# Encoder block with routed experts: gate and up weights split in two parts, and attention by pairs of heads

**Trace summary.** The page is one execution under the profiler, slowest core; times in us unless marked ns, Lnnn a source line. Parts: engine busy times, 40 slices in busy tenths (PEclk is TensorE's granted clock), DMA queues, the critical chain, the costliest instruction groups (busy, mean ns, idle before and its releaser), DMA issues.

```text
span 1338.9 us, 16963 instructions
## 1 busy us (share of the span) xinstructions
PE 1255.9 (94%) x5168; PEld 773.6 (58%) x5169; DVE 591.1 (44%) x1386; ACT 408.7 (31%) x591; POOL 502.6 (38%) x438
## 2 busy tenths in 40 slices
PE   6898989999999999999999999999999999999993
PEld 4676766666888787445555454555555455545541
DVE  6778766666234333553323333333333333333320
ACT  4333335444323222012222222222222222222220
POOL 5335321000033310035445454555555555535542
PEclk9999989999999999999999999999999999989997
DMA  5211210000222236169989898999999899989983
GB/s 192 99 63 63 95 47 1 1 1 1 95 87 105 67 129 264 51 233 320 307 289 327 303 323 284 332 335 339 332 329 325 303 336 332 321 277 330 329 292 89
DMA packets 56293, 279.52 MB, mean 209 GB/s; under 512 B 6554, under 2 KB 6682, under 8 KB 31258
## 3 DMA queue, kind: packets, MB, share of 16 engines
q1 hardware_dynamic: 44922, 243.17, 47.9%
q0 software_dynamic: 11328, 35.79, 12.1%
HBM read 257.57 MB, written 25.69 MB: 212 GB/s over the span
## 4 chain that ended last, share of the span: by engine, by line
PE 75%; DMA 12%; DVE 8%; issue 1%; ACT 1%; SPq 1%; POOL 0%; POOLq 0%
PE banks L1669 28%; DMA ring<-in_we_down 11%; PE banks L1515 5%; PE banks L1517 5%; PE banks L1516 5%; PE banks L1580 4%; PE banks L1769 4%; PE banks L1771 4%; PE banks L1770 3%; PE banks L1486 3%; PE banks L1547 3%; PE banks L1559 2%; DVE w_low L454 2%; DVE work L921 1%; PE banks L1542 1%
## 5 line engine op out<-in xcount | busy, mean ns | idle before, releaser
L1669 PE MATMUL banks<-ring,xT 128*96 128x512 f32 x1024 | 461.0, 604 | 17.6 <-DMA ring<-in_we_down 17.5
L1669 PEld LDWEIGHTS banks<-ring,xT 128*96 128x96 f32 x1024 | 166.2, 167 | 265.6 <-issue 245.2
L1429 POOL DMA_INDIRECT sum_rows<-pairs,work x64 | 138.0, 2157 | 117.5 <-issue 117.5
L454 POOL TENSOR_TENSOR down_low<-ring,down_high 128x1024 fp32r<-128x1024 f32 x63 | 175.5, 2786 | 0.0
L1515 PE MATMUL banks<-w_high,x_high 128*128 128x512 f32 x384 | 155.0, 404 | 9.8 <-DVE w_low L454 7.7
L1517 PE MATMUL banks<-w_high,x_low 128*128 128x512 f32 x384 | 151.7, 395 | 0.0
L1516 PE MATMUL banks<-w_low,x_high 128*128 128x512 f32 x384 | 151.5, 395 | 0.0
L454 POOL TENSOR_TENSOR w_low<-ring,w_high 128x512 fp32r<-128x512 f32 x44 | 67.2, 1549 | 216.3 <-ACT w_high L451 216.0
L790 ACT ACTIVATE xT<-banks 96x256 f32<-96x256 f32 (+1 forms) x68 | 25.8, 380 | 397.8 <-PE banks L1669 397.8
L1141 DVE TENSOR_TENSOR xT<-xT,banks 96x256 f32<-96x256 f32 (+1 forms) x68 | 28.4, 417 | 264.8 <-ACT xT L790 264.8
L1206 DVE TENSOR_TENSOR xT<-banks,small 128x384 f32<-128x384 f32 x128 | 65.4, 553 | 159.5 <-PE banks L1486 159.5
(11 more groups left out here) (170 smaller groups left out, 1529.0 us busy)
## 6 DMA issues: line engine op xcount, KB each, us to landing
ring<-in_we_gate SPq DMA_DIRECT2D x64, 1024.0 KB, 5.4
ring<-in_we_up SPq DMA_DIRECT2D x64, 1024.0 KB, 7.5
ring<-in_we_down SPq DMA_DIRECT2D x64, 1024.0 KB, 10.8
ring<-in_w_in SPq DMA_DIRECT2D x10, 2048.0 KB, 9.5
ring<-in_w_out SPq DMA_DIRECT2D x2, 2048.0 KB, 11.0
xs<-in_x SPq DMA_DIRECT2D x4, 512.0 KB, 5.6
ring<-in_w_branch_b SPq DMA_DIRECT2D x2, 1024.0 KB, 5.0
xn_rows<-prob SPq DMA_DIRECT2D x4, 512.0 KB, 5.3
```

The lines of the kernel that those rows point to most:

```text
L454: return eng.tensor_tensor(dst, src, high.bitcast(F32), ALU.subtract)
L1429: move_rows(ex, lambda rows: nc.gpsimd.indirect_dma_start(out=sum_rows[:, :], out_offset=bass.IndirectOffsetOnAxis(ap=dst_b[0:rows, ex.buf ...
L1669: ins = mm(bank(2)[0:m].rearrange("p (s f) -> p s f", s=2), lhs(k), w[:, :, k, :], start=(k == 0), stop=(k == K - 1))
```

**Starting point.**

| | before |
|---|---|
| TensorE matmul busy | 1255.9 us (94%) |
| VectorE busy | 591.1 us (44%) |
| ScalarE busy | 408.7 us (31%) |
| GpSimd busy | 502.6 us (38%) |
| DMA moved | 279.52 MB; expert weights 64 x 3 x 1024 KB |
| DMA queues' packets, share of 16 engines' span | 47.9% (hardware) + 12.1% (indirect) |
| attention, window 200 to 320 us | TensorE 120 of 120 us busy, VectorE 75.1, ScalarE 57.4 |
| expert loop: start of the scaling of the first and the 63rd expert's rows | 594.79 and 1312.77 us: 718.0 us for 62 turns, 11.58 each |
| start of two float32r matmuls of 512 columns behind each other | 908.03 and 908.26 us |
| VectorE low part of 128x512 while GpSimd makes low parts too (L454, window 330 to 470 us) | 1306 ns each |

**Task.**

```python
def reference(x, ...):
    xn = rms_norm(h, norm1_g); proj = xn @ w_in
    # mixer A: 4 head slots x 3 groups, dilated windows, softmax over the three groups' keys together
    ya = dilated_attention(qa, ka, va)
    # mixer B: 8 query heads, 2 key/value heads, softmax over all 512 keys
    yb = gqa_attention(qb, kb, vb)
    merged = sigmoid(g_A) * (ya @ w_branch_a) + sigmoid(g_B) * (yb @ w_branch_b)
    h = h + merged @ w_out
    xf = rms_norm(h, norm2_g)
    # 64 experts of width 256, each token goes to 8 of them; and one shared expert
    for e in range(64):
        rows = tokens_of(e)
        hb = silu(xf[rows] @ we_gate[e]) * (xf[rows] @ we_up[e])     # 1024 -> 256
        out[rows] += weight[rows, e] * (hb @ we_down[e])             # 256 -> 1024
    return h + out + shared(xf)
```

**Change tried.** Two things at once. In the expert loop the gate and up product is now split like the down product: ScalarE casts the weights (three pieces) and the gathered rows to high parts, VectorE makes the low part of 7 of 8 blocks and of the rows, GpSimd of the last block, and TensorE takes three float32r products for each block (24 matmuls of 512 columns where there were 8 of float32). The low parts of the weights have a ring of their own and the high parts two buffers; the gain of the second norm is applied before the rows are stored instead of after the gather; the load of gate and up waits for the gate and up product of three experts before, that of down comes later by itself; the order of scatter and gather on GpSimd is changed. In attention a unit is a pair of heads: the scores of the two are issued alternately from partitions 0 to 63 and 64 to 127 into two banks, and the products with the values alternately into partitions 0 to 63 and 64 to 127 of one bank; there are two buffers where there were three. Left out of the diff are the layouts of the tiles, semaphores and the prologue.

```diff
     def __init__(self, c, i=None):
-        self.c, self.i, self.buf = c, i, c % 3
-        self.n = c if i is None else 3 * i + c
-        self.third = c // 3 if i is None else i + c // 3
+        self.c, self.i, self.buf, self.half = c, i, c % 3, c % 2
+        self.n = c if i is None else TURNS * i + c
+        self.third = c // 3 if i is None else TURNS // 3 * i + c // 3
...
-            eng.wait_ge(ring_loaded[n % NSLOT], per_slot[n % NSLOT])
+            waiter.wait_ge(fd_high_ready, ex.n + 1)
+            s = expert_slot(ex)
+            low_of(eng, ffn_parts(s, low_t)[1][:, c, :], ffn_parts(s)[1][:, c, :], fd_high[:, c, :]).then_inc(done, 1)
+
+        GU_PARTS = ((K_DVE, K), (0, 3), (3, K_DVE))
+
+        def split_gate_up_low(eng, waiter, ex, part, done):
+
+            waiter.wait_ge(gu_high_ready, 3 * ex.n + part + 1)
+            s, ks = expert_slot(ex), slice(*GU_PARTS[part])
+            low_of(eng, ffn_parts(s, low_t)[0][:, :, ks, :], ffn_parts(s)[0][:, :, ks, :],
+                   gu_high[ex.half][:, :, ks, :]).then_inc(done, 1)
...
-        UNITS = []
-        for r in range(T * HA):
-            t, h = divmod(r, HA)
-            UNITS += [("A", t, h), ("B", t, 2 * h), ("B", t, 2 * h + 1)]
+        UNITS = [(br, t, h) for t in range(T)
+                 for br, h in (("A", 0), ("B", 0), ("B", 2), ("B", 4), ("A", 2), ("B", 6))]
         NU = len(UNITS)
+        SCORES = [(n, part) for n, (br, t, h) in enumerate(UNITS) for part in range(2 if br == "A" else 1)]
+        FIRST = [SCORES.index((n, 0)) for n in range(NU)]
+        WIDE = [768 if br == "A" else HALF for br, t, h in UNITS]
...
-            def load_ffn(n, gate, up, down):
+                    sp.dma_start(mask_t[:, :], a["masks"]).then_inc(second_loaded, 16)
+
+            def load_gate_up(n, gate, up):
                 w = slot(n)
-                load(n, w[:, 0:K * FF], gate.rearrange("(p k) f -> p (k f)", k=K))
-                load(n, w[:, K * FF:2 * K * FF], up.rearrange("(p k) f -> p (k f)", k=K))
-                load(n, w[:, 2 * K * FF:], down.rearrange("(p c) d -> p (c d)", c=2))
+                for i, src in enumerate((gate, up)):
+                    sp.dma_start(w[:, i * K * FF:(i + 1) * K * FF], src.rearrange("(p k) f -> p (k f)", k=K)
+                                 ).then_inc(gu_loaded[n % NSLOT], 16)
+
+            def load_down(n, down):
+                sp.dma_start(slot(n)[:, 2 * K * FF:], down.rearrange("(p c) d -> p (c d)", c=2)
+                             ).then_inc(fd_loaded[n % NSLOT], 16)
...
+            def refill(ex):
+                sp.wait_ge(gu_done, ex.n + (T - 2))
+                expert_gate_up(ex)
+                if ex.i is not None or ex.c > NSLOT:
+                    before = Expert(ex.c - 1, ex.i)
+                    sp.wait_ge(down_done, ex.n + (T - 3))
+                    expert_down(before)
+
+            refill(Expert(3))
             with sp.Fori(0, LOOPS) as i:
-                for j in range(3):
-                    ex = Expert(LOOP0 + j, i)
-                    load_expert(ex, down_done, ex.n + (T - 2))
+                for j in range(TURNS):
+                    refill(Expert(LOOP0 + j, i))
             for c in range(LAST0, E):
-                load_expert(Expert(c), down_done, c + T - 2)
+                refill(Expert(c))
+            sp.wait_ge(down_done, E - 1 + (T - 2))
+            expert_down(Expert(E - 1))
...
 
             for n in range(NU + 1):
-                if n == 3:
+                if n == 2:
                     act_e.wait_ge(chunk_loaded, 16 * (L_GATE + 1))
-                if 3 <= n < 3 + K:
-                    high_piece(L_GATE, n - 3)
+                if 2 <= n < 2 + K:
+                    high_piece(L_GATE, n - 2)
                 if n < NU:
-                    a_unit, i = n % 3 == 0, n % 3
+                    i, w = n % 2, WIDE[n]
                     act_e.wait_ge(max_ready, n + 1)
-                    wait_for(act_e, probs_turned, n - 2)
-                    nc.scalar.activation(prob[i], prob[i] if a_unit else bank(1 + i), ACT.Exp, bias=neg_max[i],
-                                         accum_out=den[i]).then_inc(probs_ready, 1)
+                    wait_for(act_e, probs_turned, n - 1)
+                    for j in range(2):
+                        part = prob[i][:, j * w:(j + 1) * w]
+                        ins = nc.scalar.activation(part, part if UNITS[n][0] == "A" else bank(2 * (FIRST[n] % 2) + j),
+                                                   ACT.Exp, bias=neg_max[i][:, j:j + 1],
+                                                   accum_out=den[i][:, j:j + 1])
+                    ins.then_inc(probs_ready, 1)
                 if n >= 1:
                     m = n - 1
                     act_e.wait_ge(probs_turned, m + 1)
-                    wait_for(act_e, pv_done, m - 2)
-                    nc.scalar.copy(probT[m % 3][:, 0:4, :],
-                                   bank(5 if m % 3 == 2 else 4).rearrange("p (j q) -> p j q", q=P)
-                                   ).then_inc(probT_act, 1)
+                    wait_for(act_e, pv_done, m - 1)
+                    for j in range(2):
+                        ins = nc.scalar.copy(probT[m % 2][j][:, 0:WIDE[m] // P, :], bank(4, WIDE[m], j * WIDE[m]).rearrange(
+                            "p (j q) -> p j q", q=P))
+                    ins.then_inc(probT_ready, 1)
...
@@ -811,33 +869,61 @@
 
             def split_down_high(ex):
 
-
-                wait_expert(act_e, ex)
-                if isinstance(ex.n, int) and ex.n == 0:
-                    act_e.wait_ge(gu_done, T)
+                wait_down(act_e, ex)
+                if ex.i is not None or ex.c:
+                    act_e.wait_ge(down_done, ex.n + T)
+                high_of(nc.scalar, fd_high, ffn_parts(expert_slot(ex))[1]).then_inc(fd_high_ready, 1)
+
+            def split_gate_up_high(ex):
+
+                wait_gate_up(act_e, ex)
+                if isinstance(ex.n, int) and ex.n == 1:
+                    act_e.wait_ge(stream_stored, 16 * T)
                 else:
-                    act_e.wait_ge(down_done, ex.n + T)
-                _, w = ffn_parts(expert_slot(ex))
-                high_of(nc.scalar, down_high, w).then_inc(down_high_ready, 1)
-
+                    act_e.wait_ge(gu_done, ex.n + (T - 1 if ex.i is not None or ex.c else T))
+                w = ffn_parts(expert_slot(ex))[0]
+                for ks in GU_PARTS:
+                    high_of(nc.scalar, gu_high[ex.half][:, :, slice(*ks), :], w[:, :, slice(*ks), :]
+                            ).then_inc(gu_high_ready, 1)
+
+            def rows_to_high(ex):
+
+                act_e.wait_ge(g_turned, ex.n + 1)
+                act_e.wait_ge(gu_done, T if isinstance(ex.n, int) and ex.n < 2 else ex.n + (T - 1))
+                high_of(nc.scalar, rows_high[ex.half],
+                        bank2(0).rearrange("p (j q) -> p j q", q=P)[:, :, 0:CAP]).then_inc(rows_high_ready, 1)
+
+            def hidden_to_high(ex):
+
+                act_e.wait_ge(hid_turned, ex.n + (T + 1))
+                act_e.wait_ge(down_done, ex.n + T)
+                high_of(nc.scalar, hid_high[:, :, 0:CAP],
+                        bank(3, FF).rearrange("p (c q) -> p c q", q=P)[:, :, 0:CAP]).then_inc(hid_high_ready, 1)
+
+            split_gate_up_high(Expert(0))
+            rows_to_high(Expert(0))
+            rows_to_high(Expert(1))
+            split_down_high(Expert(0))
+            split_gate_up_high(Expert(1))
             silu(T)
-            split_down_high(Expert(0))
+
+            def turn(ex):
+                if ex.i is not None or ex.c + 1 < E:
+                    rows_to_high(ex.next(1))
+                hidden_to_high(ex.next(-1))
+                if ex.i is not None or ex.c + 1 < E:
+                    split_gate_up_high(ex.next(1))
+                silu(ex.n + T)
+                scale_rows(ex.next(-1))
+                if ex.i is not None or ex.c < E - 1:
+                    split_down_high(ex)
             for c in range(1, LOOP0):
-                silu(T + c)
-                scale_rows(Expert(c - 1))
-                if c < E - 1:
-                    split_down_high(Expert(c))
+                turn(Expert(c))
             with act_e.Fori(0, LOOPS) as i:
-                for j in range(3):
-                    ex = Expert(LOOP0 + j, i)
-                    silu(ex.n + T)
-                    scale_rows(ex.next(-1))
-                    split_down_high(ex)
+                for j in range(TURNS):
+                    turn(Expert(LOOP0 + j, i))
             for c in range(LAST0, E):
-                silu(T + c)
-                scale_rows(Expert(c - 1))
-                if c < E - 1:
-                    split_down_high(Expert(c))
+                turn(Expert(c))
...
 
 
             for n in range(NU + 3):
-                if 5 <= n < 5 + K and n % 2:
-                    split_low(nc.vector, v, L_GATE, [n - 5], w_low_dve)
+                if 3 <= n < 3 + K and n % 2:
```

(272 more changed lines are left out.)

161 lines of the change are left out of this document (84 added, 77 removed).

**Outcome.** The kernel now needs 1.5% more time.

The changed kernel takes 1361.18 us (median of 4, 1360.0 to 1362.78) against 1343.77 us before in the same series: ratio 1.015, interval 1.010 to 1.019. It is slower, by 1.5%, and outside the predicted range.

The account below looks back on a forecast made before the run. TensorE was taken to bound attention and, with DMA busy 0.96 of the time, the expert loop. Sum: 1339 - 32 (attention) - 20 (turns) + 5 (first experts) = 1292 us, 80% range 1255 to 1340.

Parts of the forecast that it names:

- attention -32 us: Attention by pairs of heads: 109 us for all instead of 148, part of it given back, so minus 32 us.
- the 62 turns -20 us: Expert loop: 11.25 us a turn against the mean of 11.58, the earlier refill absorbing some DMA waits; minus 20 us.
- the first expert +5 us: Start of the expert loop: the first experts' splits have nothing to hide behind and cost about 5 us.
- VectorE's 8.5 us would be "stretched": Expert loop: 3.5 more low parts at 1.23 us make VectorE about 8.5 us busy, stretched where GpSimd makes low parts beside it.
- the way to the other side: Expert loop: VectorE and GpSimd hold each other up, 12.4 us a turn, 1369 us with attention's 25; slower given 0.12.
- GpSimd's sequence at 11.0 us: Expert loop: GpSimd's sequence goes from 9.4 us to 11.0, by half a low part more at 2.79 for a whole.
- TensorE's part: Expert loop: gate and up take 5.5 us instead of 7.03, TensorE's turn falls from 11.16 to about 9.6, not the bound.
- the floor of 10.7 us for DMA: Expert loop: DMA's packets fill 0.96 of a turn of 11.16 us, which leaves a floor of 10.7 us.
- 3.8 us for a B pair and 6 for an A pair: Attention: time per pair of B or A heads; a B pair needs about 3.1 us of TensorE, and some waits show.

**Why the prediction was wrong.**

The prediction summed three terms: attention -32 us, the 62 turns -20 us (11.25 us instead of 11.58), the first expert +5 us. Measured in the profiled executions: -21, +31 and +12. The forecast was 1292 us with a range up to 1340; the measured 1361 us is on the other side of the time before.

**The main cause of the loss is that VectorE and GpSimd shut each other out over their operands in SBUF.** The change gave VectorE 3.5 low parts more a turn and GpSimd half a one more. VectorE's low part of 1536 columns takes 1.75 us alone and took 5.66 us on average in the changed kernel, because GpSimd's own low parts (2.85 and 1.72 us) run beside it; in turn GpSimd's copy of a single column took 2.14 us instead of 0.62, until VectorE had ended. So VectorE was busy 94 of 100 us and GpSimd's sequence had no slack either; a turn took 12.08 us. Without the standing still, VectorE's work in a turn would be about 7.4 us (11.3 less 5.66 - 1.75) and GpSimd's about 10.5 (12.05 less 2.14 - 0.62); both are estimates. With all low parts of the experts' weights on VectorE and none on GpSimd, which is more work for VectorE, its busy time fell from 11.3 to 9.1 us a turn, the turn to 10.28 us and the kernel to 1249.88 us, 7.3% faster than before the change (interval 6.8 to 7.8%). With only the last gate/up block's low part moved from GpSimd to VectorE, 512 columns that now came first took 3.50 us and the 1536 behind them 1.75: it is the place beside GpSimd that costs, not the form. With GpSimd filling its tiles with zeros instead of reading operands, VectorE's instruction took 1.76 us; with GpSimd copying one operand it still stood still for the length of the copies and took 2.73 us on average. And what VectorE reads matters as well: beside GpSimd's low parts, 128x512 with both operands in SBUF took 1.77 us and with one of them in PSUM 0.68.

The Trainium skill, "SBUF — State Buffer", section "Who interferes with whom", says that a DVE (VectorE) instruction with two SBUF inputs contends with a GpSimd instruction that reads SBUF, not with one that only writes it. It also says that the shared ports are an exclusive lock, and that the order of issue decides who blocks. On who shuts out whom the runs agree: 5.66 us beside two-operand work, 2.73 us beside copies, 1.76 us with fills, and GpSimd's copy held to 913.07 us by a VectorE instruction that ended at 913.04. On the order they don't: VectorE's instruction is shown from 907.98 us on, and GpSimd's next low part, shown from 909.70 us, still went ahead of it. It was so in 56 of the 60 turns from 600 us on: VectorE's start is shown over 0.5 us before that of GpSimd's second low part, and VectorE ended 1.6 us after that one's end (median). Here the measurement decides. Starts on GpSimd are rough in the records, so what the order is decided by stays open.

**The step that failed** is the sentence that VectorE's 8.5 us would be "stretched" where GpSimd works beside it. The profile before showed 1306 ns for half a low part in the projections, where GpSimd makes low parts too, twice its price alone; it was read as a surcharge, and no number went into the sum. Read as exclusion it gives: VectorE 8.5 us plus GpSimd's 4.2 us (1.5 low parts at 2.79) = 12.7 us, an estimate of the worst case, against 12.08 measured. That the two are so close is partly luck, as VectorE's own work was nearer 7.4 us than 8.5. The prediction named this as the way to the other side, with 12.4 us a turn and 1369 us, and gave it 0.12. It also put GpSimd's sequence at 11.0 us (its terms, 9.4 and half of 2.79, give 10.8) in a turn of 11.25, so GpSimd had next to no room for waiting, and the 1.5 us that its copy waited for VectorE could only lengthen the turn.

**Right: TensorE's part.** In a turn the 24 gate and up matmuls took 5.6 us at full clock (904.0 to 909.6), against 7.03 before and 5.5 predicted. In every second turn, part of which ran at half clock, they took 6.9 (1012.6 to 1019.5). TensorE stopped being the bound, as said.

**Wrong: the floor of 10.7 us for DMA.** It was taken from a busy share of 0.96 of 11.16 us. That is the usual turn in the trace of before and not, as the prediction says, a number of the table, which has the mean of 11.58. With all low parts on VectorE a turn took 10.28 us at 355 GB/s and a share of 1.02. This error had no effect on the outcome.

**A second cost of work on GpSimd,** smaller and seen only once the first was gone: the low part that TensorE waits for stands behind a scatter, which waits for the one before to land (9.7 us after issue). With GpSimd filling zeros, putting the fill that TensorE waits for ahead of the scatter took the mean turn from 11.11 to 10.70 us (single runs), and TensorE's wait there was gone. In the changed kernel itself the scatter never waited for that (1.83 us ahead of it, as without any wait), so it isn't a cause of the loss. But the version with all low parts on VectorE also takes GpSimd off TensorE's path and frees GpSimd of 4.6 us a turn. How much of its 111 us (1361 to 1250) comes from that and how much from the end of the exclusion wasn't separated: the fills shorten GpSimd's instructions as well.

**Attention: right mechanism, gain too large.** The two halves of TensorE's array do work at the same time: four records of score matmuls took 1.13 us where two had taken 1.12, sixteen products with the values 1.09 us where eight had. With the attention alone changed the kernel took 1332 us against 1348, ratio 0.989 (0.983 to 0.996). The term of 32 us measured 21, and what was mis-sized in it is the waiting that comes in place of the work: TensorE, busy all 50 us from 200 to 250 us before, was busy 37.5 of them after, with 30.7 us idle over the stage ahead of the turning of probabilities. The group of the changed kernel (busy us, mean ns, idle before and its releasers):

```profile
L1670 PE MATMUL banks<-misc,prob 128*128 128x128 f32 x224 | 31.8, 291 | 30.7 <-DVE prob L1071 30.0 <-ACT ring L807 0.6
```

A stretch of six units, four B pairs and two A pairs, took 31.1 us (239.47 to 270.55 us, between score products of A), where the prediction's 3.8 us for a B pair and 6 for an A pair would have given 27.2. In it TensorE waited 7.9 us in four waits for scaled probabilities, and from 254 to 258 us it was granted 0.57 of the clock. That the chain from the maximum over the exponential to the scaled probabilities shows because there are two buffers instead of three is likely and not shown; no run has pairs with three buffers.

The Trainium skill, "TensorE: Matmul & The Clock Gate", section "The mechanism", says that matmuls of different row groups of the array overlap, starting about 4 ns apart. Here the two score products of a pair, which come from partitions 0 to 63 and 64 to 127, start mostly 6 or 7 ns apart, and so do two products with the values, which differ in their output partitions.

**The first expert: 12 us instead of 5.** TensorE stood idle 11.04 us ahead of the turning of hidden rows that precedes the second gate and up product. That isn't the length of the splits but mostly a wait: the second buffer of high parts is filled only after tiles have been stored (the kernel has ScalarE wait for that DMA), ScalarE waited 9.9 us, and the first expert's SiLU stands behind it in ScalarE's queue:

```profile
567.64 3.79 ACT L481 CAST gate_up_high<-ring 128x512 fp32r<-128x512 f32 x3 [9.88 <-DMA sum_rows<-xs]
```

**What to carry to other kernels.**

Before giving VectorE and GpSimd elementwise work side by side, look in the trace for an instruction of VectorE that costs more while GpSimd works than alone; if there is one with both operands in SBUF, add its time and that of GpSimd's instructions that read SBUF as one resource. In this kernel work that GpSimd does at 2.8 us and VectorE at 1.2 was better done by VectorE alone, though VectorE looked full. And keep what TensorE waits for out of a queue that also holds waits for DMAs to land; here that rests on one pair of single runs.

**What the runs showed of the hardware.**

TensorE's clock fell after short waits. In the changed kernel, from 900 to 1050 us, every second turn has a wait of 2.1 to 2.4 us ahead of the turning of hidden rows. Of the next 4 us the first two are granted 0.51 of the clock and the others 0.64 (columns: window, PE busy, clock, DMA share, GB/s):

```profile
1008.00:1010.00 2.00, 1.96 (x13) 1.00 0.95 360
1010.00:1012.00 2.00, 0.00 (x0) 1.00 1.00 381
1012.00:1014.00 2.00, 1.74 (x6) 0.51 0.97 410
1014.00:1016.00 2.00, 2.00 (x7) 0.64 1.02 420
1016.00:1018.00 2.00, 2.00 (x10) 1.00 0.98 131
```

At 0.51 (1.2 GHz) two matmuls of 512 columns start 0.43 us apart, at 1.00 (2.4 GHz) 0.23. In the turns between, a wait of 0.5 to 0.8 us left the clock at 1.00. Not every wait of 2.2 us was followed by a fall: in attention one at 240.2 us left the clock at 1.00 over 242 to 246 us, and one at 251.4 us was followed by 0.57 over 254 to 258. So TensorE's relief was partly spent: over 950 to 1050 us its granted clock was 0.93, where it was 1.00 before and 0.99 with all low parts on VectorE. Over the whole kernel before, 37 of 40 slices were at nine tenths or more, not all of them.
